# Order of the indirect gathers of U and V rows on GpSimd, V one group behind U

**Profile.** How to read it: one execution, slowest core, us unless ns; L and a number is a source line. 1 busy time by engine, 2 the same in 40 slices (tenths; PEclk the granted TensorE clock), 3 DMA queues, 4 the chain that set the end, 5 groups by cost and what they waited for, 6 DMA issues and landing times.

```text
span 2195.8 us, 29808 instructions
## 1 busy us (share of the span) xinstructions
PE 1870.3 (85%) x11372; PEld 1514.3 (69%) x11372; DVE 1365.4 (62%) x2217; ACT 783.3 (36%) x1235; POOL 891.7 (41%) x858
## 2 busy tenths in 40 slices
PE   7999978999899988778999888878777777777786
PEld 7999967999899987668999776676333233333332
DVE  6766764765476455657664574268878886444444
ACT  5443343543344334444443354332322323111111
POOL 5511630002552365340005012025566776677774
PEclk9999998999999999989999898789988988999999
DMA  7775634555566554334556244148899999999996
GB/s 237 220 274 183 205 112 140 167 191 198 176 212 201 196 162 156 130 106 136 173 199 202 80 141 144 49 133 326 325 390 384 404 389 381 375 410 409 410 410 275
DMA packets 248228, 516.47 MB, mean 235 GB/s; under 512 B 16017, under 2 KB 157634, under 8 KB 248130
## 3 DMA queue, kind: packets, MB, share of 16 engines
q0 software_dynamic: 83280, 302.06, 36.4%
q1 hardware_dynamic: 164178, 211.92, 28.9%
q10 hardware_dynamic: 672, 1.18, 0.2%
HBM read 509.86 MB, written 5.26 MB: 235 GB/s over the span
## 4 chain that ended last, share of the span: by engine, by line
PE 31%; POOL 24%; issue 23%; DVE 13%; DMA 5%; ACT 4%; POOLq 0%; ACTq 0%; SPq 0%; DVEq 0%
POOL GU L566 8%; POOL GV L566 8%; PE PX L593 5%; PE PX L594 5%; PE PX L595 5%; PE P L593 3%; PE P L594 3%; PE P L595 3%; POOL adaW L486 3%; DVE WL L1393 2%; DMA adaW<-in_w_ada 2%; DVE GU L1922 2%; ACT WH L1031 2%; POOL adaW L488 2%; DMA GU<-in_peer_u,M 2%
## 5 line engine op out<-in xcount | busy, mean ns | idle before, releaser
L966 PE MATMUL P<-GV,M 128*128 128x512 f32 x1024 | 516.0, 663 | 155.7 <-ACT M L1331 140.8
L593 PE MATMUL PX<-hTh,WH 128*128 128x256 f32 x1928 | 559.0, 290 | 34.3 <-DVE WL L1393 15.5
L594 PE MATMUL PX<-hTl,WH 128*128 128x256 f32 x1928 | 552.2, 286 | 0.0
L595 PE MATMUL PX<-hTh,WL 128*128 128x256 f32 x1928 | 551.9, 286 | 0.0
L966 PEld LDWEIGHTS P<-GV,M 128*128 128x128 f32 x1024 | 212.1, 212 | 454.3 <-issue 325.3
L1393 DVE TENSOR_TENSOR WL<-WR,WH 128x2048 fp32r<-128x2048 f32 x134 | 319.5, 2385 | 265.9 <-ACT WH L1031 265.7
L1922 DVE CUSTOM_DVE_ANT_0 GU<-GU,PX 128x1024 f32<-128x1024 f32 x256 | 297.4, 1218 | 205.1 <-DMA GU<-in_peer_u,M 185.6
L593 PEld LDWEIGHTS PX<-hTh,WH 128*128 128x128 f32 x1928 | 377.1, 196 | 42.4 <-DVE WL L1393 21.1
L1031 ACT ACTIVATE WH<-WR 128x2048 fp32r<-128x2048 f32 x134 | 255.8, 1909 | 350.8 <-PE P L595 191.3
L594 PEld LDWEIGHTS PX<-hTl,WH 128*128 128x128 f32 x1928 | 377.3, 196 | 0.9 <-issue 0.7
L595 PEld LDWEIGHTS PX<-hTh,WL 128*128 128x128 f32 x1928 | 376.9, 195 | 0.0
(11 more groups left out here) (279 smaller groups left out, 2266.3 us busy)
## 6 DMA issues: line engine op xcount, KB each, us to landing
WR<-in_ffn_w_up SPq DMA_DIRECT2D x88, 1024.0 KB, 7.5
WR<-in_ffn_w_down SPq DMA_DIRECT2D x44, 1024.0 KB, 6.5
adaW<-in_w_ada POOLq DMA_DIRECT2D x48, 512.0 KB, 4.9
WR<-in_diff_w_in SPq DMA_DIRECT2D x14, 1024.0 KB, 6.4
WR<-in_w_in SPq DMA_DIRECT2D x13, 1024.0 KB, 6.8
WR<-in_mem_w_kv SPq DMA_DIRECT2D x8, 1024.0 KB, 7.2
WR<-in_peer_wq SPq DMA_DIRECT2D x8, 1024.0 KB, 8.9
WR<-in_pool_w_in SPq DMA_DIRECT2D x6, 1024.0 KB, 6.5
```

Source lines behind the costliest of these rows:

```text
L593: mm(o, wh, xh, start=first, stop=False, skip_group_check=skip)
L594: mm(o, wh, xl, start=False, stop=False, skip_group_check=skip)
L595: return mm(o, wl, xh, start=False, stop=last, skip_group_check=skip)
L966: last = mm(P[2 * t + q][:], diag[:, g, i], GV[:, g, i, q * 512:q * 512 + 512], start=first and i == 0, stop=False, skip_group_check=True)
```

**Timings so far.**

- time, median of 3: 2196.6 us (2193.18 to 2200.11)
- the profiled execution: its own time: 2197.04 us
- the profiled execution: span: 2195.8 us
- first and last start of a gather: 1468.1 and 2170.2 us
- busy TensorE / VectorE / ScalarE / GpSimd: 1870.3 / 1365.4 / 783.3 / 891.7 us
- shares of the chain of waits that fall to the gathers of U and V: 8% and 8%

**Reference program.**

```python
def peer_ffn(h, w_query, sub_keys, u_emb, v_emb):
    q = (hc @ w_query).reshape(B, T_CHUNK, PEER_HEADS, 2, PEER_DKEY // 2)
    s = jnp.einsum('bthpd,hpnd->bthpn', q, sub_keys)
    s_top, i_top = lax.top_k(s, PEER_TOPK)
    ...
    e_idx = jnp.take_along_axis(cand_idx, pos, axis=-1)
    g = jax.nn.softmax(g_s, axis=-1)
    u = u_emb[e_idx]
    act = jax.nn.gelu(jnp.einsum('btd,bthkd->bthk', hc, u), approximate=False)
    return jnp.einsum('bthk,bthkd->btd', g * act, v_emb[e_idx])
```

**Change tried.** GpSimd issues U(0), U(1), V(0), U(2), V(1), U(3), V(2) and so on, where it issued U(n), V(n) in turn (after U(0), U(1), V(0), V(1)). The waits that guard the buffers are the same for each gather; the rings keep their size, and every gather is still done once. Nothing else is changed.

```diff
-        pool.wait_ge(S["index_ready"], 1)
-        for n in range(2):
+        def gather_u(n):
+            pool.wait_ge(S["index_ready"], ALL_CALLS.index((n // GROUPS, n % GROUPS * NG // 16)) + 1)
+            if n >= 2:
+                pool.wait_ge(S["dots_ready"], n - 1)
             gathers(GU, ub, u_landed, n)
-        for n in range(2):
-            gathers(GV, vb, v_landed, n)
-        for n in range(2, 2 * GROUPS):
-            call = ALL_CALLS.index((n // GROUPS, n % GROUPS * NG // 16))
-            pool.wait_ge(S["index_ready"], call + 1)
-            pool.wait_ge(S["dots_ready"], n - 1)
-            gathers(GU, ub, u_landed, n)
-            pool.wait_ge(S["v_used"], n - 1)
+        gather_u(0)
+        for n in range(2 * GROUPS):
+            if n + 1 < 2 * GROUPS:
+                gather_u(n + 1)
+            if n >= 2:
+                pool.wait_ge(S["v_used"], n - 1)
             gathers(GV, vb, v_landed, n)
             if n == GROUPS - 1:
                 pool.wait_ge(S["s_ready"], 8)
```

**Estimate beforehand.** The prediction took GpSimd's issuing to bound the kernel from 1468 us on. Its terms, 18 us (first tile) + 10 us (second tile) - 2 us (tail), gave 26 us saved, so 2171 us, between 2150 and 2190 us.

**After the run.** The edit saved 0.54% of the run time.

The kernel after the change takes 2185.7 us (median of 5, 2183.29 to 2189.92), the kernel before 2199.8 us beside it (median of 5). The ratio is 0.9946, with a 95% interval of 0.9927 to 0.9965: 8 to 16 us faster. The forecast was 2171 us, 26 us faster. The direction and the range held, the size did not: about half of the gain came.

The account below looks back on a forecast made before the run.

Parts of the forecast that it names:

- GpSimd's issue: From 1468 us on, GpSimd's issuing bounds the kernel: 1.24 us a gather, about 636 us for the 512 gathers.
- the V gathers' wait for products: Over all gathers: the 65.5 us in which V gathers wait for TensorE's products to free their buffer should nearly vanish.
- 10 us from the second tile: Second tile, VectorE only 46% busy: most of the remaining 12.4 us of V gathers' waits for products saved, 10 us.
- 18 us from the first tile: First tile, VectorE 78% busy: 18 us saved, counted of the 53.1 us of V gathers' waits for products.
- U gathers would wait for dots instead: First tile, where VectorE chooses experts: GpSimd waits for dots instead; U(n+1) needs those of n-1 about 5 us earlier.
- 2 us lost in the tail: Tail: some 2 us lost, as V(62) lands just ahead of V(63) and two 8 us groups follow one another.
- The way to the other side: V ring: DMA lands 3 us later, each of 64 groups loses nearly 1 us net, 2210 us; slower: chance 0.05.

**Why the direction was right and the size was not.**

In this section the first and the second tile are the two halves of 128 tokens that the kernel works through in turn, U(n) and V(n) are the four gathers of U rows and of V rows for group n (0 to 31 in the first tile, 32 to 63 in the second), and the "floor" is 1.28 us for each gather, the time that its 0.524 MB take at 410 GB/s. A U buffer comes free by VectorE's dots, a V buffer by TensorE's products.

The main cause of the outcome: the new order of the gathers gains only while DMA moves less than the 410 GB/s at which these gathers stop, and that is the middle of the first tile. There, from 1580 to 1840 us, the rate rose from 379 to 402 GB/s, and in about the same stretch (U(8) to the last V of the tile) the time lost over the floor fell from 17.8 to 3.1 us. From about 1890 us on both kernels run at 410 GB/s, and the order is worth nothing. With the new order in the first tile alone the kernel took 2188.1 us against 2201.1 us (ratio 0.9942, 0.9921 to 0.9963), the whole gain; with it in the second tile alone 2200.3 us (ratio 0.9999, 0.9984 to 1.0013), no gain. The direction came out right by the first tile.

- **That GpSimd's issue, 1.24 us a gather and 636 us in all, is what bounds the kernel from 1468 us on.** This is the step that failed. The bound was the transfer rate: 512 gathers of 0.524 MB at 410 GB/s are 655 us, 1.28 us each. The window of the second tile before the change said so, with 410 GB/s and a DMA share of 1.03 beside a GpSimd busy for 73.06 us of 100; the prediction used that figure only for its case of a slower kernel.
- **That the V gathers' wait for products would go.** It mostly did: from 65.5 to 25.8 us over the span. But a wait that goes is a gain only where nothing else holds GpSimd at that point. The kernel's gain, 8 to 16 us, is well under the 39.7 us that this wait lost.
- **10 us from the second tile.** Measured: none; by the profiled executions 3.1 us were lost between the last V of the first tile and the last gather. From 1890 us on the waits of 0.9 us for products in every other group were not a wait that could be taken away. They are how a GpSimd that could issue 16 gathers in 19.9 us is held to the 20.48 us that the transfers need. With half of the products left out GpSimd ran at 19.87 us for some 140 us, but the rate stayed at 410 GB/s and the time to landing grew from 6.9 to 9.9 us, until the waits and the 20.48 us were back. With half V rows the pace fell to 19.98 us, and these waits were gone.
- **18 us from the first tile.** Mis-sized: 13 us by the median of the run with the new order in that tile alone (2201.1 - 2188.1). In the traces of before and of the full change, 14.7 us came from its middle and 1.5 us were given back at its start. The estimate took a third of 53.1 us of waits for products, of which 8.6 us (V(33), V(34) and V(36)) lie at the start of the second tile and not in the first. In the middle of the first tile the limit became the transfer rate: 402 GB/s of the 410.
- **That U gathers would wait for dots instead, where VectorE chooses experts.** Right, and too lightly priced. Up to U(8) GpSimd waits 22.0 us for dots, as long as it waited before for products and dots together (18.0 + 3.4 us). At U(8), at 1572.40 us, it has waited 7.95 us for the dots of group 6 with V(7) behind it in the queue, which before had been issued by then. GpSimd works in order, so a gather that could go waits behind one that can't: the products of group 5, which free the buffer of V(7), had ended at 1569.1 us, so up to 3.3 of the 7.95 us went to the order. The stage as a whole lost 1.5 us. The prediction has each U gather wait for its dots "about 5 us earlier in GpSimd's order". That is a place in the queue only: from U(4) on a U gather stands three groups of gathers behind the one whose buffer it takes in either order, so it comes earlier only against work of VectorE that does not move with the gathers, such as the choice of experts.
- **2 us lost in the tail.** From the start of the last gather to the end of the span it is 26.0 instead of 25.6 us. V(63) waits 4.69 us for the products of V(61) ahead of that, where it did not wait before, which is part of the 3.1 us lost in the second tile; the last two groups' products follow one another, as forecast, in 17 us.
- **The way to the other side,** that V lands later and the ring of V grows too short at 410 GB/s, for 2210 us. Its sum does not come out: 64 groups that each lose nearly 1 us would be some 60 us, not the 13 us between 2196.6 and 2210. V did land later (7.9 us instead of 6.1 us in the second tile), but by less than the 3 us assumed, and it cost nothing, because the rate was the limit and not the latency.

The Trainium skill's page "DMA: Bandwidth & Descriptors", section "Specifications", gives 16 DMA engines for a core and a fabric ceiling of 435 GB/s. By that figure 512 gathers would take an estimated 617 us, less than GpSimd's 636 us, and issue would have been the bound. The measurement decides: these gathers stop at 410 GB/s before and after the change, with the new order in either tile alone, and with half of the products, and 512 of them take 655 us at that rate.

A reading to beware of: after the change the chain of waits in the second tile runs through V's landing (7.74 us) and the products (8.72 us), a loop that closes in exactly the 20.48 us of the pace. It looks like a ring that is too short. But the landing time in it is partly queueing, and it stretches until the loop fits the rate. With the new order in the whole kernel a V group's longer products took 8.7 us and landing 7.9 us (landing times are medians behind 2005 us); with the new order in the second tile alone, where the granted clock was 1.00, 7.1 and 9.3 us; with half of the products 6.75 and 9.8 us. The sum is 16.4 to 16.6 us each time, and the period 20.48 us.

**What to carry to other kernels.**

Before a wait is counted as a gain, divide the bytes of the stage by the rate that the trace's fullest windows reach, and compare that floor with the issue time; here 655 us against 636 us, and from 1890 us on the kernel before already stood on the floor. Where two traces repeat with the same period to a hundredth of a microsecond although the work was reordered, look for a resource that neither order touches. Time to landing under a full queue is a result, not a cost: look whether it grows from one period to the next while the rate stands still, as it did here by 0.6 us with each 16 gathers when half of the products were left out. To tell a ring that is too short from a rate that is used up, change the consumer and the bytes one at a time.

**What the runs showed of the hardware.**

- Indirect gathers of 128 rows of 4 KB, issued back to back by GpSimd on one core, ran at 410 GB/s (8.39 MB in 20.48 us) in all the orders tried, and no faster when GpSimd issued them at 19.87 us for 16: then the time to landing grew by 0.6 us with each 16. Their issue (0.94 us busy and 0.30 us between) is only 3% faster than that.
- With half V rows (2 KB) the issue of one such gather still took 0.948 us, against 0.939 us for whole rows: at 128 rows its cost did not fall with the bytes.
- The busy time of a gather on GpSimd, 0.94 us, ended long before its data landed (5.0 to 9.6 us, medians between 1900 and 2100 us). The Trainium skill's page "Perfetto Trace Analysis", section "DMA Instruction — SWDGE (GPSIMD)", says that such a record ends when the descriptors have been made and not when the data has been moved; this trace agrees.
